# Memory cross-attention: branch weight folded into the memory values, probabilities divided before the projection

**Profile.** The page is one execution under the profiler, slowest core; times in us unless marked ns, Lnnn a source line. Parts: engine busy times, 40 slices in busy tenths (PEclk is TensorE's granted clock), DMA queues, the critical chain, the costliest instruction groups (busy, mean ns, idle before and its releaser), DMA issues.

```text
span 3006.6 us, 46424 instructions; the slowest of 8 cores (2993.8 to 3006.6 us)
## 1 busy us (share of the span) xinstructions
PE 2920.5 (97%) x16194; PEld 1422.2 (47%) x16194; DVE 1022.0 (34%) x1722; ACT 1284.7 (43%) x2194; POOL 209.8 (7%) x303
## 2 busy tenths in 40 slices
PE   6999999999999999999999999999999999999999
PEld 3455555445444444444445555554444444444444
DVE  3344444323344422123213443442333444221211
ACT  4577676324471432134116677761336514320110
POOL 1211000001000000000000000000010000000000
PEclk9999999999999999999999999999999999999999
DMA  8899301337322545575571211013462226444323
GB/s 173 98 113 116 48 1 22 36 43 113 36 36 37 188 124 133 157 186 136 138 130 15 34 18 22 5 19 50 64 84 29 49 29 214 119 130 152 108 81 102
DMA packets 238287, 254.50 MB, mean 85 GB/s; under 512 B 43594, under 2 KB 191216, under 8 KB 238064
## 3 DMA queue, kind: packets, MB, share of 16 engines
q0 software_dynamic: 169648, 153.65, 31.9%
q1 hardware_dynamic: 67488, 97.54, 11.3%
q10 hardware_dynamic: 928, 0.35, 0.1%
HBM read 293.99 MB, written 50.86 MB: 115 GB/s over the span
## 4 chain that ended last, share of the span: by engine, by line
PE 91%; DMA 3%; issue 2%; ACT 2%; DVE 2%; SPq 0%; DVEq 0%; ACTq 0%; POOL 0%; POOLq 0%
PE bank L961 73%; PE bank_tr L961 5%; PE bank L1038 4%; PE bank L1021 4%; PE bank L874 3%; DMA out<-Q 1%; DMA W<-w_in 1%; PE bank_tr L874 1%; ACT pb L1174 0%; PE bank_tr L988 0%; ACT tmp L1164 0%; PE bank L1025 0%; PE bank L1046 0%; DVE tmp L1339 0%; DVE R L1324 0%
## 5 line engine op out<-in xcount | busy, mean ns | idle before, releaser
L961 PE MATMUL bank<-R,W 128*128 128x512 bf16 x4416 | 1044.6, 380 | 13.1 <-DVE R L1324 4.5
L961 PEld LDWEIGHTS bank<-R,W 128*128 128x128 bf16 x4416 | 425.5, 98 | 501.9 <-issue 26.9
L1174 ACT ACTIVATE pb<-bank,bias_all,key_scale 128x512 bf16<-128x512 f32 (+3 forms) x640 | 445.2, 712 | 218.7 <-PE bank L1021 133.9
L961 PE MATMUL bank<-VYC,W 128*128 128x512 bf16 (+1 forms) x1600 | 363.0, 370 | 0.0
L961 PE MATMUL bank<-R,VYC 128*128 128x512 bf16 x1472 | 329.5, 380 | 0.0
L1214 ACT ACTIVATE tmp<-bank 128x512 f32<-128x512 f32 x176 | 104.9, 597 | 474.8 <-PE bank L961 474.5
L1180 ACT ACTIVATE tmp<-bank 128x512 f32<-128x512 f32 x192 | 114.5, 597 | 437.2 <-PE bank L961 436.9
L1437 DVE TENSOR_TENSOR VYC<-bank,tmp 128x512 bf16<-128x512 f32 x176 | 121.7, 691 | 479.2 <-PE bank L961 410.2
L1038 PE MATMUL bank<-VYC,pb 128*128 128x129 bf16 x2176 | 228.5, 220 | 24.5 <-DVE tmp L1339 18.8
L1038 PEld LDWEIGHTS bank<-VYC,pb 128*128 128x128 bf16 x2176 | 169.5, 98 | 161.6 <-issue 58.4
L961 PEld LDWEIGHTS bank<-VYC,W 128*128 128x128 bf16 x1600 | 156.3, 98 | 177.0 <-issue 2.4
(11 more groups left out here) (141 smaller groups left out, 2480.1 us busy)
## 6 DMA issues: line engine op xcount, KB each, us to landing
W<-w_in POOLq DMA_DIRECT2D x62, 512.0 KB, 8.6
xt<-x SPq DMA_DIRECT2D x52, 512.0 KB, 5.8
Q<-out SPq DMA_DIRECT2D x64, 256.0 KB, 3.5
out<-Q SPq DMA_DIRECT2D x64, 256.0 KB, 2.8
VYC<-w_fg POOLq DMA_DIRECT2D x24, 512.0 KB, 7.0
W<-w_fu POOLq DMA_DIRECT2D x22, 512.0 KB, 5.5
VYC<-w_fu POOLq DMA_DIRECT2D x22, 512.0 KB, 4.5
W<-w_fo POOLq DMA_DIRECT2D x22, 512.0 KB, 4.3
```

Of the source, the lines that this page charges most:

```text
L961: m = nc.tensor.matmul(out, lhsT=l, rhs=r, start=(i == 0), stop=(i == len(pairs) - 1))
L1174: act(out=pbs[place[step]][:, c0:512], in_=bank[place[("qk", k)]][:, c0:512], func=AF.Exp, scale=key_scales(h, j // 4)[:, j % 4:j % 4 + 1] ...
```

**Timings so far.**

| | us |
|---|---|
| median of two timed runs | 3126.87 (3005.18 and 3248.57) |
| profiled execution, its own time | 3008.16 |
| span of the slowest core in the profile | 3006.6 |
| TensorE busy | 2920.5 (97%) |
| ScalarE busy | 1284.7 (43%) |
| VectorE busy | 1022.0 (34%) |
| GpSimd busy | 209.8 (7%) |

**Task.**

```python
def memory_cross_attention(q, mem_n, w_mem_kv, q_g, k_g):
    kv = mem_n @ w_mem_kv                                # 256 memory tokens
    k = kv[..., :XA_WIDTH].reshape(b, -1, 4, 256)        # 4 heads of 256
    v = kv[..., XA_WIDTH:].reshape(b, -1, 4, 256)
    q, k = rms_norm(q, q_g), rms_norm(k, k_g)
    logits = einsum('bshd,bmhd->bhsm', q, k) / sqrt(256)
    p = softmax(logits)
    return einsum('bhsm,bmhd->bshd', p, v).reshape(b, s, XA_WIDTH)
...
    merged = (sigmoid(ga) * (y_conv @ w_br_conv)
              + sigmoid(gb) * (y_fox @ w_br_fox)
              + sigmoid(gc) * (y_xa @ w_br_xa))          # each 2048 x 1024 by 1024 x 1024
    x = x + merged @ w_o
    # then RMSNorm, SwiGLU feed-forward, residual add
```

**Modification.** Before, each pair (head, T) multiplied the unnormalised probabilities with the head's values (four matmuls of 512 columns, `xpv`), VectorE divided the product by the sum on its way out of PSUM (`yxa`), and the merge projected the result by the branch weight. After, the values are computed transposed (`mv`, with the weight as the stationary operand), then each head's values are multiplied with that head's 256 rows of the branch weight (`vw`, 16 outputs of two matmuls per batch entry, woven into the conv merge). In the memory attention VectorE divides the probabilities themselves (`pnorm`, two per pair), and the merge's projection multiplies them with the `vw` tiles, again eight matmuls per output. The branch weight is loaded for `vw`, in four quarters, and no longer for the projection.

```diff
@@ order_mem
-    for half in range(2):
-        for mt in range(2):
-            out.append([("mm", ("mv", b, half, mt)), ("mvev", (b, half, mt))])
+    for hx in range(4):
+        out.append([step for c in range(2) for step in (("mm", ("mv", b, hx, c)), ("mvev", (b, hx, c)))])
+    for pair in range(2):
+        for half in range(2):
+            for hx in (2 * pair, 2 * pair + 1):
+                out.append([step for mc in range(2)
+                            for step in (("mm", ("vw", b, hx, mc, half)), ("vwev", (b, hx, mc, half)))])
...
@@ order_xa
-            chunk += [("xl", k), ("xlln", k), ("xlrec", k)]
-            for c in range(2):
-                chunk += [("xpv", k + (c,)), ("yxa", k + (c,))]
+            chunk += [("xl", k), ("xlln", k), ("xlrec", k), ("pnorm", k + (0,)), ("pnorm", k + (1,))]
...
@@ chunks
-                chunks[("mv", b, half, kh)] = (4, wmkv[rows_, D + half * 512:D + (half + 1) * 512])
+                chunks[("vw", b, half, kh)] = (4, wbr["xa"][rows_, cols_])
...
-                                  ("cb", w_in, OFF_CB), ("mk", wmkv, 0), ("xq", w_in, OFF_XQ)):
+                                  ("cb", w_in, OFF_CB), ("mk", wmkv, 0), ("mv", wmkv, D), ("xq", w_in, OFF_XQ)):
...
@@ places
-                "mv": lambda k: ("mvev", k[1:]), "cc": lambda k: ("ccev", k[1:]), "cv": lambda k: ("umul", k[1:]),
+                "mv": lambda k: ("mvev", k[1:]), "vw": lambda k: ("vwev", k[1:]), "cc": lambda k: ("ccev", k[1:]), "cv": lambda k: ("umul", k[1:]),
...
-        elif kind == "xpv":
-            take(step, "bank", next_of(*XA_RING), ("yxa", k))
...
-            take(step, "pb", next_of("pb", range(4)), ("xpv", k[:3] + (1,)))
+            take(step, "pb", next_of("pb", range(4)), ("pnorm", k))
...
@@ operands
-                if what == "mv":
-                    _, b, half, mt = k
-                    return [(memT_v[:, kc, mt * 128:(mt + 1) * 128], ws[kc // 4][:, kc % 4, :], cs[kc // 4])
-                            for kc in range(KC)]
+                if what == "vw":
+                    _, b, hx, mc, half = k
+                    return [(xa_vT[:, 2 * hx + c, mc * 128:(mc + 1) * 128], ws[0][:, 2 * (hx % 2) + c, :], cs[0])
+                            for c in range(2)]
+                if k[:2] == ("proj", "xa"):
+                    _, _, b, f, T = k
+                    return [(vw_tile(hx, mc)[:, f * 128:(f + 1) * 128], yc_v[:, 2 * hx + mc, tcols(T)], None)
+                            for hx in range(4) for mc in range(2)]
...
-                if what == "mk":
+                if what in ("mk", "mv"):
                     _, b, hx, c = k
                     return [(ws[0][:, kc, c * 128:(c + 1) * 128], memT_v[:, kc, :], cs[0]) for kc in range(KC)]
...
@@ tensor_program
-                elif kind == "xpv":
-                    b, hx, T, c = k
-                    f = 2 * hx + c
-                    e.wait_ge(*at("mvev", (b, 1, 1)))
-                    e.wait_ge(*at("xexp", (b, hx, T, 1)))
-                    group(bank[place[step]], [(xa_V[:, mc, f * 128:(f + 1) * 128],
-                                               pbs[place[("xexp", (b, hx, T, mc))]][:]) for mc in range(2)],
-                          sem["xpv"])
...
@@ scalar_program
+                elif kind == "vwev":
+                    b, hx, mc, half = k
+                    e.wait_ge(*at("mm", ("vw",) + k))
+
+                    e.wait_ge(*at("mm", ("mv", b, 3, 1)))
+                    act(out=vw_tile(hx, mc)[:, half * 512:(half + 1) * 512], in_=bank[place[("mm", ("vw",) + k)]],
+                        func=AF.Copy).then_inc(sem["vwev"], 1)
...
@@ vector_program
-                elif kind == "yxa":
-                    b, hx, T, c = k
+                elif kind == "pnorm":
+                    b, hx, T, mc = k
                     e.wait_ge(*at("xlrec", k[:3]))
-                    e.wait_ge(*at("xpv", k))
                     e.wait_ge(*at("mm", ("proj", "conv", b, 7, 3)))
-                    nc.vector.tensor_tensor(out=yc_v[:, 2 * hx + c, tcols(T)], in0=bank[place[("xpv", k)]],
-                                            in1=tmp_of("xlln", k[:3])[:], op=ALU.mult).then_inc(sem["yxa"], 1)
+                    nc.vector.tensor_tensor(out=yc_v[:, 2 * hx + mc, tcols(T)], in0=pbs[place[("xexp", k)]][:],
+                                            in1=tmp_of("xlln", k[:3])[:], op=ALU.mult).then_inc(sem["pnorm"], 1)
```

More of the change, by code:

```diff
@@ L394, in build_program @@
                 chunks.update(stationary_chunks("gate", b, (name,), p, w_in, GATE_OFF[name]))
-                chunks.update(stationary_chunks("proj", b, (name,), p, wbr[name], 0))
+                if name != "xa":
+                    chunks.update(stationary_chunks("proj", b, (name,), p, wbr[name], 0))
         for hb in range(2):
@@ L402, in chunks_of @@
         what = k[0]
-        if what in ("v", "wo", "mv"):
-            b, half = (k[1], k[2]) if what == "mv" else (k[1], k[3])
-            return [(what, b, half, kh) for kh in range(2)]
+        if what in ("v", "wo"):
+            return [(what, k[1], k[3], kh) for kh in range(2)]
+        if what == "vw":
+            _, b, hx, mc, half = k
+            return [("vw", b, half, hx // 2)]
+        if k[:2] == ("proj", "xa"):
+            return []
         if what == "fo":
@@ L410, in chunks_of @@
             return [("kq"[which], b, h // 2)]
-        if what in ("xq", "mk"):
+        if what in ("xq", "mk", "mv"):
             return [k[:3]]
@@ L490, in build_program @@
     G_RING = ("G", (5, 6, 7))
-    mm_ring = {"kq": G_RING, "cc": G_RING, "cv": G_RING, "cb": G_RING, "mk": ("mk", (4, 5)), "mv": ("mk", (4, 5)),
+    mm_ring = {"kq": G_RING, "cc": G_RING, "cv": G_RING, "cb": G_RING, "mk": ("mk", (4, 5)), "mv": ("mk", (4, 5)), "vw": ("mk", (4, 5)),
                "wo": ("wo", (3, 4, 5, 6)), "fg": ("F", (0, 1, 2)), "fu": ("F", (0, 1, 2))}
@@ L551, in build_program @@
         elif kind == "xlln":
-            take(step, "tmp", next_of("tmp23", (2, 3)), ("yxa", k + (1,)))
+            take(step, "tmp", next_of("tmp23", (2, 3)), ("pnorm", k + (1,)))
         elif kind == "lfadd":
@@ L667, in build_program @@
         xa_kT = Q0[:].rearrange("p (a b) -> p a b", a=KC)
-        xa_V = Q1[:].rearrange("p (a b) -> p a b", a=2)
+        xa_vT = Q1[:].rearrange("p (a b) -> p a b", a=KC)
         yts = [q[:].bitcast(F32)[:, i * 512:(i + 1) * 512] for q in (Q0, Q1) for i in range(2)]
@@ L715, in chunk_tile, with vw_tile @@
                 flat = VYC[:, 22528 + i * 2048:22528 + (i + 1) * 2048]
-            return flat.rearrange("p (a b) -> p a b", a=4 if c[0] in ("v", "wo", "mv", "fo") else 8)
+            return flat.rearrange("p (a b) -> p a b", a=4 if c[0] in ("v", "wo", "vw", "fo") else 8)
+        def vw_tile(hx, mc):
+            c0 = (2048 + (2 * hx + mc) * 1024) % 8192
+            return VYC[:, c0:c0 + 1024]
         def col(i):
@@ L778, in sync_program @@
                     if s >= 3:
-                        e.wait_ge(*at("xpv", (b, 3, 3, 1)))
+                        e.wait_ge(*at("xqk", (b, 3, 3, 1)))
                     nc.sync.dma_start(out=xts[s], in_=src).then_inc(s_x[s], 16)
@@ L922, in tensor_program @@
                 free = before.get(step)
-                if kind in ("ss", "tr", "wf", "dz", "dc", "de", "cols", "qk", "xqk", "xpv", "xl", "pv", "ytr") and free:
+                if kind in ("ss", "tr", "wf", "dz", "dc", "de", "cols", "qk", "xqk", "xl", "pv", "ytr") and free:
                     e.wait_ge(*at(*free))
@@ L948, in tensor_program @@
                             else:
-                                e.wait_ge(*at("yxa", (b, 3, T, 1)))
+                                e.wait_ge(*at("vwev", (b, 3, 1, 1)))
+                                e.wait_ge(*at("pnorm", (b, 3, T, 1)))
                         elif what in ("mk", "mv"):
                             e.wait_ge(*transposed(("m", k[1], 1)))
+                        elif what == "vw":
+                            for c in range(2):
+                                e.wait_ge(*at("mvev", (k[1], k[2], c)))
                         elif what == "wo":
@@ L959, in tensor_program @@
                         l, r, c = pairs[i]
-                        e.wait_ge(s_w[w_place[c]], w_value[c])
+                        if c:
+                            e.wait_ge(s_w[w_place[c]], w_value[c])
                         m = nc.tensor.matmul(out, lhsT=l, rhs=r, start=(i == 0), stop=(i == len(pairs) - 1))
@@ L1182, in scalar_program @@
                 elif kind == "mvev":
-                    b, half, mt = k
+                    b, hx, c = k
                     e.wait_ge(*at("mm", ("mv",) + k))
                     if b:
-                        e.wait_ge(*at("xpv", (b - 1, 3, 3, 1)))
-                    act(out=xa_V[:, mt, half * 512:(half + 1) * 512], in_=bank[place[("mm", ("mv",) + k)]],
+                        e.wait_ge(*at("mm", ("vw", b - 1, 3, 1, 1)))
+                    act(out=xa_vT[:, 2 * hx + c, :], in_=bank[place[("mm", ("mv",) + k)]][:, 0:NMEM],
```

(2 more changed lines are left out.)

**Forecast.** TensorE, busy 97% of the span, was taken to bound the kernel. 3,008.2 + 15.2 - 6.4 = 3,017 us, or 3,016 at 0.22 us per matmul; predicted was 3,015 us, between 3,000 and 3,028.

**Outcome.** Change in run time: +0.3%.

| | before | after |
|---|---|---|
| median of all timed executions, us | 3008.82 (16) | 3015.94 (17) |
| ratio of after to before | | 1.003, interval 1.002 to 1.0039 |
| span of the slowest core, us | 3006.6 | 3014.7 |
| TensorE busy, us | 2920.5 | 2908.2 |
| ScalarE busy, us | 1284.7 | 1302.4 |

The kernel became slower by 0.3%: 0.003 x 3,007 us is 9 us, with 6 to 12 us as the interval. The medians of the table are of all executions, while the ratio leaves out those in a slower state of the chip, of which one had entered the median of 3,126.87 us known before. TensorE is busy 12.3 us less, and the kernel is still longer.

What follows compares the result with a forecast made beforehand.

Steps and rivals of the forecast that it cites:

- The total: Whole kernel: predicted 3,015 us, from 3,008.2 + 15.2 - 6.4 = 3,017, or 3,016 with faster matmuls; within 2% had chance 0.97.
- the attention loop: Memory attention: removed matmuls worth 27.8 us in all if TensorE were the only limit, but only 6.4 us given back.
- The added matmuls on the path: Conv merge: 32 added 512-column matmuls per batch cost 7.6 us, 15.2 us in all, fully on the path.
- The values' projection in another shape: Values' own projection: 32 matmuls of 512 columns become 64 of 256, also 7.6 us, so no change.
- The ring, not TensorE alone, already sets the 6.1 us: Memory attention before the change: dependent steps through three engines, from scores to next score weight load, set the 6.1 us step.
- The ring's length, 6.0 us: Memory attention after the change: steps of about 6.0 us, saving 0.1 us x 15 per batch.
- ScalarE would reach the norm's sums hardly sooner: Memory attention: without the four matmuls the norm's sums come sooner, but ScalarE reaches them little sooner.
- The last two turns: End of each batch's memory attention: the last two steps, having no next query, save 1.7 us per batch.
- VectorE's cost for the division: Memory attention: the new multiplications on VectorE cost what the old ones did.
- Late weight: Conv merge: eight branch-weight quarter blocks, landing 8.6 us after issue, fully exposed add 69 us; slower by over 2%, chance 0.02.

**Why the sum held, and which of its steps were wrong.**

**The cause of the outcome.** The added matmuls, values by branch weight, cost TensorE their full time, 6.92 us per batch entry, in a stage where it has no gap, while the removed ones, worth 64 x 0.216 = 13.8 us per batch entry, gave back only 3.35 and 3.65 us. The memory attention's turn could fall from 6.10 to 5.93 us and no further, because a ring of steps holds it there, one behind the other in the order in which ScalarE runs them: score matmuls, then on ScalarE two exponentials, logarithm and reciprocal of the sum, logarithm and root of the next query norm, then two query multiplications on VectorE, which the next scores read. TensorE's own 24 matmuls of such a turn are 5.18 us. With only the order changed, the query norm ahead of the sum and the division, the changed kernel's turn fell to 5.31 us and the kernel from 3,016 to 3,000 us (ratio to before 1.003 to 0.9965, 19.5 us).

**The total.** Forecast was 3,015 us, 7 us over the 3,008 of the kernel before as it had been profiled; measured were 3,015.94 us and a ratio of 1.003, 9 us. That the two agree so well is in part luck. The forecast's terms, +15.2 for the added matmuls and -6.4 for the attention loop, sum to 8.8 us and so to 3,017, or to 3,016 with 0.22 us for a matmul; for the step to 3,015 no reason was given. Measured were +13.84 and -7.0, 6.8 us, and 1.3 us more outside these stages that no term stood for. The median of 3,126.87 us, known before the forecast, was rightly not its base: 3,008.82 us was measured.

**The added matmuls on the path: right.** Forecast was 7.6 us per batch entry by the group's busy time, or 0.22 us each; measured were 6.92, 0.216 each. The busy time of a group, 0.237 us per matmul, is too large by a tenth as a price. With one of two matmuls of each added product left out the stage was 3.45 us shorter.

**The values' projection in another shape: right.** 64 matmuls of 256 columns took 7.7 us of busy time, where 32 of 512 had taken 7.6, and the added products alone, 32 x 0.216 = 6.91 us, make up the whole growth of the stage.

**"The ring, not TensorE alone, already sets the 6.1 us": wrong, and this is the step that failed.** It was read from a weight load that stood idle for 0.20 us and began 0.11 us after the query multiplications. But that load began 0.14 us ahead of its matmul (839.15 and 839.29), and the matmul started 0.216 us after the one before it, as in any stream. The ring had 0.11 us to spare in eleven of fourteen turns; in the other three the scores did start late behind VectorE, 0.42 us in all, which is why the mean is 6.10 and not 6.07. The same reordering that freed the changed kernel left the old one at 1.0003 of its time. Before, TensorE's 28 matmuls (6.04 us) and a PSUM bank freed by the second exponential (6.07 us) set the turn, and the ring's 5.96 us stood just below them. With half of the removed matmuls gone and nothing else changed, the turn stayed at 6.07 us. That it was the bank that held it there is read from the trace; no run gave the sums another bank.

**The ring's length, 6.0 us: mis-sized, with the right outcome.** It was taken as the old turn less 0.1. Measured were 5.91, and 14 turns gave 0.17 us each, 2.4 us, instead of 1.5 us. That ScalarE would reach the norm's sums hardly sooner was right: its logarithm of them starts 2.95 us after the scores in both kernels (833.22 and 836.17 before, 832.76 and 835.71 after). The ring was 5.96 us before; what it lost is on VectorE, whose division now starts 0.10 us after the reciprocal where it had started 0.17 us after.

**The last two turns: mis-sized, and a wait missed.** From the scores of the last turn to the sum of the last pair the time fell from 6.65 to 4.74 us, 1.91 us. Of this 0.87 is four matmuls; the rest is a wait of 0.88 us in the profile, at 890.69 before, of a value product behind an exponential, and it went with the products. The last four products are gone too, 0.87 us more: 2.8 us instead of 1.7. Against them stands a new wait of 1.67 us at the merge's projection of the last block, which without the products arrives before VectorE has divided. The terms of this stage sum to 2.4 + 2.8 - 1.67 = 3.5 us; forecast 3.2.

**VectorE's cost for the division: right.** Two took 1.29 us from SBUF as they had from PSUM (688 and 687 ns each). With them moved behind the query multiplications nothing changed (1.0029), so they alone do not set the ring's length, though the chain of waits names their line for 18%. The Trainium skill, "VectorE: DVE Perf Modes", What auto-detection actually checks, says that a two-source operation gets its double rate if every tensor is 16-bit. The reciprocal here is f32, and the trace agrees in that 16-bit probabilities brought nothing: 688 ns against 687 with f32 products. No run had all three in 16 bits.

**Late weight: did not happen.** TensorE waited for no weight in the conv merge; loads landed after 7.5 us.

**What to carry to other kernels.**

Removing matmuls from a software pipeline is worth what the next limit leaves, so list the limits of a turn side by side (matmuls x spacing, the ring through the other engines, the buffer ring) before pricing the removal. Here they were 6.04, 5.96 and 6.07 us, and 0.87 us of matmuls bought 0.17. Work moved out of such a loop into a stage where TensorE is full is paid at full price, so here the move paid only with the loop's ring taken out of the way: one reordering of steps turned 9 us of loss into 10 us of gain. The Trainium skill, "Perfetto Trace Analysis", Optimization Strategy, advises to follow the gaps of the engine to the semaphore that ends them, and says that a steady repeated gap can mean too little SBUF or PSUM. Both happened in this loop: 0.56 us per turn behind VectorE after the change, 0.30 us per turn behind a PSUM bank in the old kernel with half of its value products left out.

**What the runs showed of the hardware.**

An idle weight load is not an idle TensorE. In the kernel before, the load at 839.15 us had stood 0.20 us and no matmul was late; at 833.19 it had stood 0.42 us and the matmul at 833.22 was 0.12 us late, with no idle time on the matmul row; after the change the load stood 1.03 us in most turns and the matmuls 0.56 by the profile, 0.73 by their starts. The distance between the starts of matmuls is the one to read.

Matmuls of 512 columns in a stream start 0.216 us apart at a granted clock of 1.00, 2.4 GHz (16 in 3.45 us), each with its own weight load in the shadow, while the profile shows 379 ns for one and 0.237 us of busy time per matmul in a group. The Trainium skill, "TensorE: Matmul & The Clock Gate", Back-to-back issue gap, gives N/2.4 + 2.5 ns for an isolated gap, 216 ns for 512 columns, which the trace has in its streams, and 131 ns for a sustained stream, where the trace has 216: the measurement decides.
